# Issuing output stores from Pool's queue, with new orders for the front of a fused encoder layer

### Which function is being tuned?

```python
def reference(x, pre_norm_g, w_in, rel_bias, attn_sink, pool_w, pool_scale, w_out, post_norm_g):
    B, S, _ = x.shape                     # 1, 16384; D_MODEL 1024
    ...
    for l in range(DEPTH):                # DEPTH = 1
        h = rmsnorm(x, pre_norm_g[l])
        proj = jnp.einsum('bsd,de->bse', h, w_in[l])
        q, k, v, g_a, u_p, g_p = jnp.split(proj, splits, axis=-1)
        ...
        a = banded_attention(q, k, v, rel_bias, attn_sink[l]) * jax.nn.silu(g_a)
        p = multiscale_pool(u_p, pool_w[l], pool_scale[l]) * jax.nn.silu(g_p)
        mixed = jnp.einsum('bse,ed->bsd', jnp.concatenate([a, p], axis=-1), w_out[l])
        x = x + rmsnorm(mixed, post_norm_g[l])
    return x
```

### What was edited?

The 14 full-tile stores are issued by Pool (`pool.dma_start`) behind the addition and a wait for it; each store has a semaphore of its own, `os0` to `os15`, in place of two shared by all. SyncE passes over `st.0` to `st.13`, and its reloads wait for the store's own semaphore. Stores 14 and 15 stay on SyncE. The front of `ORDER_TEXT`, up to `qk.3.0`, and `FRONT_TEXT` have new orders of the same tokens.

```diff
 ORDER_TEXT = """
-warm.8.0 xs.0 xs.1 xs.2 xq.0 xr.0 bias xr.1 xr.2 xr.3 xr.4 xt.0 xs.3 xt.1 xq.1 xt.2 xq.2 xq.3 xt.3 warm.8.1 xq.4 warm.8.2 warm.8.3 cast.0 cast.1
-    cast.2 warm.8.4 xs.4 xt.4 cast.3 k.0 cast.4 cast.5 v.0 qj.0 qj.1 xr.5 xs.5 xr.6 xs.6 qj.2 qj.3 xq.5 xq.6 q.0.0 xr.7 warm.8.5 q.0.1 q.0.2 xt.5 xt.6
-    xq.7 xq.8 q.0.3 warm.12.6 xq.9 k.1 warm.12.7 xs.7 xs.8 v.1 xt.7 xt.8
-qk.0.0 q.1.0 xr.8 q.1.1
-qk.0.1 xr.9 pt.0.0 cast.6
-qk.0.2 q.1.2 xs.9 cast.7 cast.8 cast.9
-qk.0.3 pv.0.0 q.1.3 pt.0.1 pt.0.2
-qk.1.0 u.0.0 uh pv.0.1 edge cast.10 cast.11 wa.0.0.0 xt.9 pv.0.2 pt.0.3 u.0.1 yt.0.0
-qk.1.1 cast.12 pv.0.3 u.0.2
...
+warm.8.0 xr.0 xq.0 xq.1 xs.0 xs.1 xs.2 xt.0 xt.1 xs.3 xq.2 xq.3 warm.8.1 xt.2 xt.3 xs.4 xr.1 xr.2 warm.8.2 xq.4 xr.3 cast.0 warm.8.3 xr.4 cast.1
+    cast.2 k.0 xt.4 bias cast.3 cast.4 v.0 qj.0 cast.5 xs.5 xq.5 qj.1 qj.2 xr.5 qj.3 xr.6 xr.7 warm.8.4 xt.5 warm.8.5 warm.12.6 q.0.0 xs.6 xs.7 q.0.1
+    xq.6 xq.7 xr.8 xq.8 warm.12.7 q.0.2 q.0.3 xs.8 xt.6 k.1 xt.7 xt.8 xq.9 v.1
+qk.0.0 q.1.0 xs.9
+qk.0.1 xt.9 xr.9 pt.0.0 q.1.1 cast.6 cast.7
+qk.0.2 cast.8 k.2 pv.0.0 q.1.2 cast.9
+qk.0.3 q.1.3
+qk.1.0 pt.0.1 pt.0.2 edge u.0.0
+qk.1.1 uh pt.0.3 pt.1.0 pv.0.1
...
 FRONT_TEXT = """
-slot.0 slot.1 slot.2 slot.3 slot.4 early.0 early.1 early.2 early.3 early.4 early.5 slot.5 slot.6 slot.7 bias.0 slot.8 bias.1 bias.2 slot.9 bias.3
-    bias.4 bias.5 bias.6 early.6 early.7 bias.7 early.8 early.9 poolw.0
+slot.0 slot.1 slot.2 slot.3 slot.4 early.0 early.1 early.2 early.3 early.4 early.5 slot.5 slot.6 slot.7 slot.8 bias.0 bias.1 slot.9 bias.2 bias.3
+    early.6 bias.4 bias.5 bias.6 early.7 bias.7 early.8 poolw.0 early.9
 """
...
         def store(t):
             src = slot(("rs", t))
-            if t < 14:
-                sp.wait_ge(sig["pool_res"], t + 1)
-                sp.dma_start(out=y_d[t * 128:(t + 1) * 128, :], in_=src).then_inc(sig[f"os{t % 2}"], 16)
-                return
...
             if tok[0] == "st":
-                store(tok[1])
+                if tok[1] >= 14:
+                    store(tok[1])
             elif tok[0] == "ld":
                 t = tok[1]
-                sp.wait_ge(sig[f"os{t % 2}"], 16 * (t // 2 + 1))
+                sp.wait_ge(sig[f"os{t}"], 16)
                 load(LOAD_NO["rs", t] + NSLOT)
...
                 pool.wait_ge(sig["dve_out"], 2 * t + 2)
                 pool.tensor_tensor(out=slot(tok), in0=os_[:, t % 2, :], in1=slot(tok), op=ALU.add).then_inc(sig["pool_res"], 1)
+                pool.wait_ge(sig["pool_res"], t + 1)
+                pool.dma_start(out=y_d[t * 128:(t + 1) * 128, :], in_=slot(tok)).then_inc(sig[f"os{t}"], 16)
```

More of the change, by code:

```diff
@@ L83 @@
-qk.3.0 wout.2 wout.3 wout.4 post.0.2 dt.3.0 dt.3.1 pv.2.0 pt.2.2 pt.2.3 pv.2.1
+warm.8.0 xr.0 xq.0 xq.1 xs.0 xs.1 xs.2 xt.0 xt.1 xs.3 xq.2 xq.3 warm.8.1 xt.2 xt.3 xs.4 xr.1 xr.2 warm.8.2 xq.4 xr.3 cast.0 warm.8.3 xr.4 cast.1
[3 more added lines that the diff above has]
+qk.0.1 xt.9 xr.9 pt.0.0 q.1.1 cast.6 cast.7
@@ new lines @@
+qk.0.2 cast.8 k.2 pv.0.0 q.1.2 cast.9
+qk.0.3 q.1.3
+qk.1.0 pt.0.1 pt.0.2 edge u.0.0
+qk.1.1 uh pt.0.3 pt.1.0 pv.0.1
+qk.1.2 u.0.1 cast.10 wa.0.0.0 u.0.2 pv.0.2 cast.11 cast.12 cast.13 cast.14 yt.0.0 pt.1.1 pv.0.3 u.0.3 on.0
+qk.1.3 wa.0.1.0 wa.0.1.1 yt.0.1 pt.1.2 ga.0.0
+qk.2.0 wa.0.2.0 wa.0.2.1 wa.0.2.2 gate.ga.0.0 ga.0.1 pv.1.0
+qk.2.1 pt.1.3 cast.15 cast.16 cast.17 yt.0.2 ga.0.2 ga.0.3 wa.0.3.0 wa.0.3.1 wa.0.3.2 gate.ga.0.1
+qk.2.2 gate.ga.0.2 wout.0 gate.ga.0.3 gate.gp.0.0 pt.2.0 pt.2.1 gp.0.0 gp.0.1 wa.0.3.3 pv.1.1
@@ L84 @@
+qk.2.3 wout.1 pp.0.0 post.0.0 post.0.1 gate.gp.0.1 yt.0.3 pv.1.2 u.1.0 on.1 v.2 wout.2 uc.1 pv.1.3
+qk.3.0 gp.0.2 wout.3 wout.4 post.0.2 dt.3.0 pp.0.1 dt.3.1 pv.2.0 pt.2.2 pt.2.3 pv.2.1
 qk.3.1 wa.1.0.0 wa.1.1.0 wa.1.1.1 yt.1.0 u.1.1 gp.0.3 gate.gp.0.2 gate.gp.0.3 ot.0 pv.2.2 on.2 u.1.2 pv.2.3
@@ L289, in ht_pieces @@
     return out
-SEMS = """ld_e ld_gpre ld_sink ld_small ld_late ld_post scr hank0 hank1 os0 os1 pe_group
+SEMS = """ld_e ld_gpre ld_sink ld_small ld_late ld_post scr hank0 hank1 pe_group
 act_warm act_tab act_sq act_cast act_k act_v act_q act_u act_tanh act_exp act_sqo act_root
@@ L295 @@
 pool_ident pool_mrow pool_small pool_tab pool_edge pool_rc pool_poolw pool_mneg pool_bias pool_cast pool_wout pool_xb pool_uc pool_win
-pool_e8 pool_ey pool_res pool_r0 pool_rstd pool_r2 pool_rstd2""".split() + [f"ld{i}" for i in range(NSLOT)] + [f"lw{i}" for i in range(EARLY)] + [f"sp_pT{i}" for i in range(NPT)] + ["oh0", "oh1"]
+pool_e8 pool_ey pool_res pool_r0 pool_rstd pool_r2 pool_rstd2""".split() + [f"ld{i}" for i in range(NSLOT)] + [f"lw{i}" for i in range(EARLY)] + [f"sp_pT{i}" for i in range(NPT)] + [f"os{t}" for t in range(16)] + ["oh0", "oh1"]
 def build_nc():
@@ L460, in store @@
                 sp.wait_ge(sig["dve_res"], 1)
-            sp.dma_start(out=y_d[t * 128:(t + 1) * 128, 0:512], in_=src[:, 0:512]).then_inc(sig[f"os{t % 2}"], 16)
+            sp.dma_start(out=y_d[t * 128:(t + 1) * 128, 0:512], in_=src[:, 0:512]).then_inc(sig[f"os{t}"], 16)
             if t == 14:
@@ L502, in sp_program @@
                     sp.dma_start(out=gpost[:], in_=gpost_d[:, :]).then_inc(sig["ld_post"], 16)
-        sp.wait_ge(sig["os0"], 16 * 8)
-        sp.wait_ge(sig["os1"], 16 * 8)
+        for t in range(16):
+            sp.wait_ge(sig[f"os{t}"], 16)
         for t in (14, 15):
```

### Where does the old version spend its time?

The page is one execution under the profiler, slowest core; times in us unless marked ns, Lnnn a source line. Parts: engine busy times, 40 slices in busy tenths (PEclk is TensorE's granted clock), DMA queues, the critical chain, the costliest instruction groups (busy, mean ns, idle before and its releaser), DMA issues.

```text
span 269.9 us, 7572 instructions; the slowest of 8 cores (266.5 to 269.9 us)
## 1 busy us (share of the span) xinstructions
PE 248.3 (92%) x2042; PEld 146.3 (54%) x2042; DVE 183.0 (68%) x455; ACT 180.5 (67%) x462; POOL 148.0 (55%) x201
## 2 busy tenths in 40 slices
PE   0559998999999999999999999899999999999991
PEld 0248484555546545456575765664545555455650
DVE  5562254668688667787586746777684669888866
ACT  2564676979656477677596865668586488667552
POOL 2186232779827679566087582515177455614583
PEclk9999999999999999999999999999999999999998
DMA  4899999977856949676994859997936466289634
GB/s 144 285 296 330 249 208 285 372 253 200 248 186 177 182 128 259 121 180 178 228 88 86 111 129 262 226 161 221 218 62 166 39 211 164 60 241 190 236 124 186
DMA packets 55021, 51.90 MB, mean 192 GB/s; under 512 B 40453, under 2 KB 43014, under 8 KB 54982
## 3 DMA queue, kind: packets, MB, share of 16 engines
q1 hardware_dynamic: 54272, 51.26, 77.1%
q10 hardware_dynamic: 710, 0.17, 0.3%
HBM read 33.53 MB, written 8.45 MB: 156 GB/s over the span
## 4 chain that ended last, share of the span: by engine, by line
PE 83%; DMA 6%; issue 3%; DVE 2%; ACT 1%; POOL 1%; ACTq 1%; DVEq 0%; POOLq 0%; SPq 0%
PE ring L581 35%; PE ring L668 20%; PE sS L610 7%; PE ob L633 4%; DMA sb_tb<-kmask_ends 4%; DMA sb_PT<-sb_P 3%; PE ring L557 3%; PE ring L548 3%; PE ring L537 2%; PE ring L569 2%; PE ring L620 2%; PE ring L641 1%; PE ob L585 1%; PE ring L651 1%; POOL sb_rstd L923 1%
## 5 line engine op out<-in xcount | busy, mean ns | idle before, releaser
L581 PE MATMUL ring<-sb_hT,sb_Win_b 128*128 128x512 bf16 (+4 forms) x608 | 111.6, 334 | 0.5 <-DVE sb_hT L794 0.5
L755 ACT ACTIVATE sb_P<-sb_sc,sb_nm 128x385 bf16<-128x385 f32 x128 | 78.2, 612 | 38.9 <-DVE sb_nm L828 29.9
L828 DVE CUSTOM_DVE_ANT_0 sb_sc<-sS,sb_B 128x385 f32<-128x385 f32 x128 | 66.4, 555 | 27.8 <-PE sS L610 19.1
L581 PEld LDWEIGHTS ring<-sb_hT,sb_Win_b 128*128 128x128 bf16 x608 | 53.6, 98 | 46.5 <-issue 2.0
L668 PE MATMUL ring<-sb_Wout_b,sb_G 128*128 128x512 bf16 x256 | 60.5, 379 | 0.1
L668 PEld LDWEIGHTS ring<-sb_Wout_b,sb_G 128*128 128x128 bf16 x256 | 24.1, 98 | 25.2 <-issue 0.5
L1031 POOL TENSOR_TENSOR sb_slots<-sb_os,sb_slots 128x1024 f32<-128x1024 f32 x14 | 33.3, 2392 | 0.0
L610 PE MATMUL sS<-sb_kz,sb_qT 128*128 128x384 bf16 x128 | 31.9, 327 | 0.4 <-DVE sb_nm L828 0.3
L927 POOL TENSOR_SCALAR sb_r<-sb_ms 128x1 f32<-128x1 f32 x15 | 4.5, 300 | 49.4 <-ACT sb_junk L761 49.2
L761 ACT ACTIVATE sb_junk<-ring 128x512 bf16<-128x512 f32 x32 | 18.9, 591 | 11.9 <-PE ring L668 10.7
L804 DVE SCALAR_TENSOR_TENSOR sb_G<-sb_tt,ring 128x512 bf16<-128x512 f32 x32 | 21.3, 682 | 4.6 <-ACT sb_tt L734 4.6
(11 more groups left out here) (96 smaller groups left out, 333.6 us busy)
## 6 DMA issues: line engine op xcount, KB each, us to landing
sb_slots<-x_ext SPq DMA_DIRECT2D x34, 512.0 KB, 5.4
y<-sb_slots SPq DMA_DIRECT2D x14, 512.0 KB, 3.8
sb_slots<-w_in SPq DMA_DIRECT2D x8, 512.0 KB, 11.4
sb_slots<-w_out SPq DMA_DIRECT2D x8, 512.0 KB, 5.3
sb_Wout_b<-w_in SPq DMA_DIRECT2D x4, 512.0 KB, 13.3
sb_G<-w_in SPq DMA_DIRECT2D x4, 512.0 KB, 15.0
sb_B<-tab_scr SPq DMA_DIRECT2D x8, 144.0 KB, 10.9
sb_os<-w_in SPq DMA_DIRECT2D x2, 512.0 KB, 13.4
```

The source lines that it names most:

```text
L581: m = pe.matmul(bank(tok)[:, off:off + m_], lhsT=Win_b[:, dk, wcol:wcol + 128], rhs=hT[:, dk, col:col + m_], start=(dk == 0), stop=(dk == 7))
L755: act.activation(out=P[:, (n - 1) % 3, 31 + 385 * g:416 + 385 * g], in_=sc[:, g, :], func=AF.Exp, bias=nm[:, g:g + 1], scale=-1.0, accum_o ...
L828: dve.tensor_tensor_reduce(out=sc[:, g, :], in0=sS[:, g, 0:385], in1=B[:, 4 * (c // 2) + 2 * g + c % 2, 1 - g:386 - g][:, ::-1], scale=-1. ...
```

### What were the times without the change?

| what | value |
|---|---|
| time, median of 3 runs | 270.7 us (270.24 to 271.51) |
| the profiled execution | 271.18 us, span of its slowest core 269.9 us |
| spans of the 8 cores | 266.5 to 269.9 us |
| TensorE busy | 248.3 us, 92% |
| VectorE, ScalarE, Pool busy | 183.0, 180.5, 148.0 us |
| DMA queue of SyncE and its like (q1) | 51.26 MB, 77.1% of 16 engines' span |
| granted clock of TensorE | 0.994 to 0.999 by core |

### What was expected?

The prediction took TensorE to set the pace beyond the front. Its terms summed as 270.7 - 0.9 (stores off SyncE) - 0.6 (new front) + 0.1 (Pool's issues) = 269.3 us, range 267.0 to 272.0.

### What happened to the run time?

The kernel now needs 0.95% more time.

The changed kernel takes 273.9 us (median of 6 runs) beside 271.07 us for the kernel before in the same comparison; the ratio is 1.0095, 95% interval 1.0062 to 1.0128, so about 2.6 us were lost. One of the six runs took 314.13 us, with four cores at a granted clock of 0.82 to 0.87; the ratio leaves it out. The forecast was 269.3 us with a range of 267.0 to 272.0.

What follows compares the result with a forecast made beforehand.

Steps and rivals of the forecast that it cites:

- TensorE sets the pace between the front and the end.: Beyond the front, TensorE was taken to set the pace: busy 19.58 of 20 us between 20 and 40 us.
- Taking the stores off SyncE gives 0.9 us.: Between 150 and 180 us, earlier stores would free the transposes feeding PV: 0.9 us gained, bounded by 1.74 us idle.
- The new front is worth 0.6 us.: In the front, k.0 earlier and most fillers elsewhere: 0.6 us taken of up to 2 us, DMA engines being full.
- Pool absorbs an issue of about 1 us, for a charge of 0.1 us.: Behind each 2.39 us Pool addition, an added wait and issue of about 1 us, charged 0.1 us in total.
- The strongest way to the other side, 273.0 us through a slow issue on Pool.: Slow Pool issues delay x-tile scaling and pool windows, 0.2 us fourteen times, no front gain: 273.0 us; chance of slower 0.18.

### Why the forecast of a gain was wrong

The main cause of the 2.6 us lost is Pool's own time at the very end of the kernel. An addition with its store behind it took Pool 3.58 us instead of 2.33 us: 0.56 us until the issue began, 0.65 us for the issue. In the last 15 us Pool adds the residuals of tiles 12 and 13 and only then computes the rstd of tile 14, on which VectorE's norm, the last additions and the last stores hang. VectorE waited 2.76 us for it instead of 0.63, and the time from the last output-projection matmul to the last residual step grew from 2.9 to 4.7 us on every core. The mean span of the cores grew by 2.6 us: 1.7 us lie there and 0.5 us in the stretch behind it; the output projections before it took 1.3 us longer, and all that stands ahead of them took 0.9 us less. With stores 11, 12 and 13 alone put back on SyncE, the changed kernel took as long as the kernel before, ratio 1.0000 (0.9969 to 1.0031); with those three alone moved to Pool, the kernel before became 1.0118 times as long (1.0072 to 1.0163).

Point by point:

- *TensorE sets the pace between the front and the end.* Right. It is busy 28.3 to 30 of every 30 us from 60 to 240 us on the slowest core of both kernels. That fits with how little SyncE's freedom brought.
- *Taking the stores off SyncE gives 0.9 us.* It didn't come. SyncE's waits for additions and landed stores did go (14.6 and 9.3 us to 0 and 0.4 us, the second of which the forecast had expected to stay), but its waits for the exp that feeds a transpose rose from 44.6 to 58.8 us. The 1.74 us of idle TensorE that bounded this gain was that of the one profiled core. The mean over eight cores between 150 and 180 us was 0.37 us before and 0.15 us after. The eleven stores outside the tail, moved to Pool alone, made the kernel 0.44% (0.19 to 0.69) slower, not faster.
- *The new front is worth 0.6 us.* About right: the new order tables alone gave a ratio of 0.9971 (0.994 to 1.0002), 0.8 us, though the interval just includes no gain. With the tables alone the first key projection did start 3.4 us earlier, but the first scores didn't (39.7 instead of 38.7 us; 38.6 us in the changed kernel), with the DMA engines full before and after the change (shares 1.04 and 1.03 between 20 and 40 us).
- *Pool absorbs an issue of about 1 us, for a charge of 0.1 us.* This is the step that failed. The size of one issue was near, 1.25 us all told. (It was worked out from issues of 0.5 us on SyncE; the row named for it shows 0.38 us, and a neighbour in the trace, at 154.42 us, 0.51 us.) But the charge was set by Pool's busy share (16.2 of 30 us late in the run), an average over a stretch where TensorE sets the pace. In the last 15 us Pool had 0.39 us to spare ahead of the one result that the end waits for, and two issues of 1.25 us went in there. The charge should have been 2 x 1.25 - 0.39 = 2.1 us on VectorE's wait, of which 1.7 us reached the last residual step.
- *The strongest way to the other side, 273.0 us through a slow issue on Pool.* Near the time measured, for another reason, and by luck: 0.2 us fourteen times on 270.7 us are 273.5 us, not 273.0. The issue took 1.7 times as long as SyncE's (0.645 and 0.38 us), not several times. The term spread 0.2 us over fourteen stores and put the harm on x tiles and pool windows; three of the fourteen were enough for the loss.

The Trainium skill's page DMA: Bandwidth & Descriptors, section Issuing engines are not separate DMA queues, says that issuing from several engines saves only the sequencer's time for starting a transfer. The trace agrees: over the 14 stores and eight cores the median landed in 3.6 us from SyncE and in 3.5 us from Pool, and what moved was the issuing time, off a queue with time to spare.

Not settled: the 0.44% of the first eleven stores, and why the stretch from the last residual step to the end grew from 3.0 to 3.5 us. It did so with Pool's time at the end: it was 3.6 us in the kernel whose Pool computed a spare power and whose stores hadn't moved, and 3.0 us again with the last three stores back on SyncE. In the changed kernel TensorE also idled 0.70 us between 120 and 150 us instead of 0.17 (means over the cores). It took both parts of the change: 0.04 us with the new tables alone, 0.23 us with the stores alone. On its slowest core the reload behind store 0 goes out at 124.8 us and the transposes behind it crowd together; it was not tried whether that is the cause.

### What carries over to other kernels?

Before work is put on an engine "with time to spare", look up where that engine stands on the path of the last tile: a busy share says nothing about the last few microseconds, in which a wait counts almost in full (here 1.7 of 2.1 us). Moving DMA issues can pay if the queue they leave holds something up on most cores; here TensorE idled for more than 0.2 us between 150 and 180 us on two of eight. Take the idle time of the engine that sets the pace from all cores, not from the slowest. If issues are moved all the same, decide on the last few by themselves: here three of fourteen made the loss.

### What did the runs show of the hardware?

- A store of 128x1024 f32 cost SyncE a median of 0.38 us of issue (nine in ten 0.33 to 0.52 us), and Pool 0.57 to 0.80 us (median 0.645), through another queue of the changed kernel's profile (packets, MB, share of the time of 16 engines):

```profile
q1 hardware_dynamic: 52256, 43.92, 66.7%
q0 software_dynamic: 2016, 7.34, 7.7%
```

- The Trainium skill's page DMA: Bandwidth & Descriptors, section Issuing engine by pattern, gives plain loads and stores to SyncE and calls its path generally faster. By the issue times above the trace agrees. Over all 14 stores the landing shows no difference (3.6 and 3.5 us), but they meet other traffic at other moments. The last two full stores, of tiles 12 and 13, landed in 2.7 us from SyncE and in 3.0 us from Pool (medians over eight cores), which agrees too.
- Behind an addition of 128x1024 on Pool, with the same wait on its semaphore, a small Pool operation started after 0.15 us and a DMA issue after 0.56 to 0.64 us. The extra 0.4 us came with all 14 stores and is a third of what a store cost Pool.
